# Feed-forward blocks that run on into each other, with the adaLN products cut into pieces

### Which function is being tuned?

```python
def adaln_params(cond, w_ada, b_ada):
    m = jax.nn.silu(cond) @ w_ada + b_ada          # 1024 -> 9 x 1024
    ...

def swiglu(h, w_gu, w_dn):
    a, u = jnp.split(h @ w_gu, 2, axis=-1)
    return (jax.nn.silu(a) * u) @ w_dn

def trunk_layer(x, mod, lp, k_ctx=None, v_ctx=None):
    sh1, sc1, g1, sh2, sc2, g2, sh3, sc3, g3 = mod
    h = modulate(rms_norm(x, lp['g_ff1']), sh1, sc1)
    x = x + 0.5 * g1 * swiglu(h, lp['w_ff1_in'], lp['w_ff1_out'])
    h = modulate(rms_norm(x, lp['g_mix']), sh2, sc2)
    ...                                             # projections, pooling, attention, merge
    x = x + g2 * (merged @ lp['w_out'])
    h = modulate(rms_norm(x, lp['g_ff2']), sh3, sc3)
    x = x + 0.5 * g3 * swiglu(h, lp['w_ff2_in'], lp['w_ff2_out'])
```

### What does the change do?

The two nested loops over blocks and steps become one loop over (block, tile). The down products of a block's last tile now stand between the gate and up products of the next block's first tile. The adaLN units from 12 on are no longer multiplied behind the block: in steps 1 to 3 of blocks 1 to 8 one unit is done per step, its two output pieces of eight small matmuls each ahead of the third and the seventh down product. Each piece takes a bank of the ring of the down products and is added to its bias by one VectorE instruction. The gate and up units are given back after the last gate and up products, the down unit one step into the next block.

```diff
-    for b in range(NBLK):
-        for step in range(ntt + 1):
...
+    items = [(b, step) for b in range(NBLK) for step in range(ntt)]
+    prev = None
+    for cur in items + [None]:
+        b, step = cur if cur else (NBLK, 0)
+        first, last = which == 0 and b == 0, b >= NBLK - 1
...
+        riders = []
+        if which == 0 and 0 < b < 9 and 1 <= step <= 3:
+            riders = [(12 + 3 * (b - 1) + step - 1, bb) for bb in range(2)]
...
+        for m in range(8):
+            if m == 4 and cur:
+                gate_up(1)
+                pump(2)
+            if riders and m in (2, 6):
+                u, bb = riders.pop(0)
+                o.put("adap", u, bb, bank=rings["DN"].next())
+                if bb == 1:
+                    o.give_back("ada", u)
+            if prev:
+                o.put("dn", which, prev[0], tiles[prev[1]], m, bank=rings["DN"].next())
...
+        if cur and step == ntt - 1:
+            o.give_back("ffg", which, b)
+            o.give_back("ffu", which, b)
...
+        if prev and prev[1] == ntt - 1:
+            o.give_back("ffd", which, prev[0])
...
-        elif which == 0 and 12 + 3 * (b - 1) < 36:
-            us = range(12 + 3 * (b - 1), 15 + 3 * (b - 1))
-            bank = rings["C"].next()
-            ada_order(o, us, bank)
-            o.put("adaev", us[0], 3, bank=bank)
...
+            def adap(u, bb):
+                b = BANK["adap", u, bb]
+                take_bank(b, sig["mod"], ADA_AT[u, bb])
+                unit_landed(q, ("ada", u))
+                w = unit_view(("ada", u))
+                for kc in range(8):
+                    mm = e.matmul(bank_ap(b)[:, 0:2], lhsT=w[:, kc, bb * 128:(bb + 1) * 128], rhs=CONDB[:, kc, :],
+                                  start=kc == 0, stop=kc == 7)
+                mm.then_inc(sig["adap"], 1)
...
+            def adap(u, bb):
+                k = 2 * u + bb
+                q.wait_ge(sig["ld_bada"], 16)
+                q.wait_ge(sig["adap"], after("adap", u, bb))
+                e.tensor_scalar(out=MODT[:, k, :], in0=bank_ap(BANK["adap", u, bb])[:, 0:2],
+                                scalar1=BADA[:, k:k + 1], scalar2=None, op0=ALU.add).then_inc(sig["mod"], 1)
```

More of the change, by code:

```diff
@@ L269, in ff_order @@
     ntt = len(tiles)
-    for b in range(NBLK):
-        first = b == 0 and which == 0
-        last = b == NBLK - 1
-        for step in range(ntt + 1):
[L274 to L281, removed]
-                    bank = rings["C"].next()
[L283 to L305, removed]
-        elif which == 0 and 12 + 3 * (b - 1) < 36:
-            us = range(12 + 3 * (b - 1), 15 + 3 * (b - 1))
-            bank = rings["C"].next()
-            ada_order(o, us, bank)
-            o.put("adaev", us[0], 3, bank=bank)
-        if which == 0 and b == 9:
-            for i in range(3, 9):
-                o.put("der", i)
@@ new lines, in ff_order, with gate_up @@
+    items = [(b, step) for b in range(NBLK) for step in range(ntt)]
[3 more added lines that the diff above has]
+        first, last = which == 0 and b == 0, b >= NBLK - 1
+        while side and side[0][0] <= step and not last:
+            pump(1)
+        riders = []
+        if which == 0 and 0 < b < 9 and 1 <= step <= 3:
+            riders = [(12 + 3 * (b - 1) + step - 1, bb) for bb in range(2)]
+        def gate_up(jj):
+            o.put("gu", which, b, tiles[step], jj, bank=(rings["A"].next(), rings["A"].next()))
+        if cur:
+            gate_up(0)
+            pump(3)
+            if first and step + 1 < ntt:
+                run_all(norm_order(o, NORMS[step + 1], rings["B"]))
+            if first and step == 1:
+                bank = rings["C"].next()
+                ada_order(o, range(8, 12), bank)
+                o.put("adaev", 8, 4, bank=bank)
+                o.put("der", 2)
+        for m in range(8):
[9 more added lines that the diff above has]
+                o.put("dn", which, prev[0], tiles[prev[1]], m, bank=rings["DN"].next())
+                if which == 1 and prev[0] == NBLK - 1:
+                    o.put("out", tiles[prev[1]], m)
+                pump(3 if last else 2)
+        if cur and step == ntt - 1:
+            o.give_back("ffg", which, b)
+            o.give_back("ffu", which, b)
+        if prev and which == 0 and prev[0] == NBLK - 1:
+            t = tiles[prev[1]]
+            if t < 4:
+                o.put("spill", t)
+            side.append((prev[1], norm_order(o, NORMS[5 + t], rings["B"], gap=4)))
+        if prev and prev[1] == ntt - 1:
+            o.give_back("ffd", which, prev[0])
+            if which == 0 and prev[0] == 0:
+                o.put("mixconst")
+            if which == 0 and prev[0] == 9:
+                for i in range(3, 9):
+                    o.put("der", i)
+        prev = cur
@@ L529 @@
     "sq_a sq_p sq_v stat ln rstd sc_v sc_p xn_a xn_v "
-    "ada mod der gate up sil hb dn y "
+    "ada adap mod der gate up sil hb dn y "
     "qk qsq qst qln qrs qn kcast v vst vb "
@@ L687, in xnview @@
             return XN[:, c, t0:t0 + n]
-        SQ_AT, SC_AT, MOD_AT, PS_AT = {}, {}, {}, {}
+        SQ_AT, SC_AT, MOD_AT, PS_AT, ADA_AT = {}, {}, {}, {}, {}
         cnt = Count()
@@ L703, in build_program @@
                 PS_AT[st] = cnt.add("ps")
+            elif st[0] == "adaev":
+                k = cnt.add("ada")
+                for u in range(st[1], st[1] + st[2]):
+                    ADA_AT[u, 1] = k
+            elif st[0] == "adap":
+                ADA_AT[st[1:]] = cnt.add("ada")
         ADA_GROUPS = [st[1:] for st in o.steps if st[0] == "adaev"]
@@ L734, in unit_done @@
             if tag[0] == "ada":
-                return sig["ada"], after("ada", tag[1])
+                if tag[1] < 12:
+                    return sig["ada"], after("ada", tag[1])
+                return sig["adap"], after("adap", tag[1], 1)
             if tag[0] in ("ffg", "ffu"):
@@ L822, in ada @@
                 if u == group:
-                    take_bank(b, sig["mod"], after("adaev", group, units))
+                    take_bank(b, sig["mod"], ADA_AT[u, 1])
                 q.wait_ge(sig["condb"], 1)
@@ L1055, in wo @@
                 mm.then_inc(sig["wom"], 1)
-            do = dict(ada=ada, stat=stat, gu=gu, dn=dn, qk=qk, qkn=qkn, v=v, phalo=phalo, p=p, pmix=pmix, cs=cs,
+            do = dict(ada=ada, adap=adap, stat=stat, gu=gu, dn=dn, qk=qk, qkn=qkn, v=v, phalo=phalo, p=p, pmix=pmix, cs=cs,
                       cpv=cpv, cturn=cturn, ls=ls, lpv=lpv, lturn=lturn, gate=gate, br=br, wo=wo)
@@ L1238, in adaev @@
                 ev.then_inc(sig["mod"], 1)
+            def adap(u, bb):
[4 more added lines that the diff above has]
+                                scalar1=BADA[:, k:k + 1], scalar2=None, op0=ALU.add).then_inc(sig["mod"], 1)
             def der(i):
                 src = MODT[:, i * 8:(i + 1) * 8, :]
-                q.wait_ge(sig["mod"], next(after("adaev", g, n) for g, n in ADA_GROUPS if g <= 4 * i + 3 < g + n))
+                q.wait_ge(sig["mod"], ADA_AT[4 * i + 3, 1])
                 if i % 3 == 0:
@@ L1471, in wo @@
                                        op0=ALU.mult, op1=ALU.add).then_inc(sig["wo"], 1)
-            do = dict(sq=sq, sc=sc, mod=mod, adaev=adaev, der=der, gu=gu, dn=dn, mixconst=mixconst, qkn=qkn,
+            do = dict(sq=sq, sc=sc, mod=mod, adaev=adaev, adap=adap, der=der, gu=gu, dn=dn, mixconst=mixconst, qkn=qkn,
                       vones=vones, v=v, ppad=ppad, phalo=phalo, p=p, psum=psum, pedge=pedge, pdiff=pdiff, cpv=cpv,
```

### What did one profiled run look like?

How to read it: one execution, slowest core, us unless ns; L and a number is a source line. 1 busy time by engine, 2 the same in 40 slices (tenths; PEclk the granted TensorE clock), 3 DMA queues, 4 the chain that set the end, 5 groups by cost and what they waited for, 6 DMA issues and landing times.

```text
span 1678.4 us, 25279 instructions; the slowest of 8 cores (1673.0 to 1678.4 us)
## 1 busy us (share of the span) xinstructions
PE 1517.8 (90%) x8548; PEld 693.4 (41%) x8548; DVE 948.3 (57%) x1646; ACT 493.0 (29%) x739; POOL 159.1 (9%) x235
## 2 busy tenths in 40 slices
PE   1679999999999996688888998999999999999998
PEld 1234444444444442233444444444334444444443
DVE  2256566555675565455546564455466666666666
ACT  2551111101111016665746566044421011111110
POOL 2231000000000013300000000021200000000000
PEclk9889999999999998799999899999999999999999
DMA  9905432344323422347325265574222222222005
GB/s 176 246 10 92 76 55 41 56 76 76 53 41 58 76 70 109 88 88 170 66 58 136 86 139 128 121 170 76 51 38 38 38 38 38 38 39 38 13 1 201
DMA packets 35786, 134.68 MB, mean 80 GB/s; under 512 B 5072, under 2 KB 5200, under 8 KB 33616
## 3 DMA queue, kind: packets, MB, share of 16 engines
q0 software_dynamic: 22560, 79.88, 29.3%
q1 hardware_dynamic: 13104, 53.18, 9.4%
HBM read 191.95 MB, written 20.97 MB: 127 GB/s over the span
## 4 chain that ended last, share of the span: by engine, by line
PE 79%; DVE 6%; DMA 5%; issue 4%; ACT 4%; POOL 1%; DVEq 0%; ACTq 0%; POOLq 0%; SPq 0%
PE ps L815 48%; PE ps L864 18%; PE ps L1053 3%; DMA arena<-wts 3%; PE ps L1042 3%; DVE arena L1271 3%; PE ps L896 2%; PE ps L842 1%; ACT arena L1097 1%; PE ps L988 1%; PE ps L1011 1%; DMA arena<-xin 1%; DVE arena L1215 1%; POOL arena L1503 1%; DMA arena<-ebias 1%
## 5 line engine op out<-in xcount | busy, mean ns | idle before, releaser
L815 PE MATMUL ps<-arena 128*128 128x512 bf16 (+1 forms) x4096 | 919.2, 378 | 24.5 <-DMA arena<-wts 6.9
L815 PEld LDWEIGHTS ps<-arena 128*128 128x128 bf16 x4096 | 403.7, 100 | 485.8 <-issue 71.5
L1271 DVE SCALAR_TENSOR_TENSOR arena<-ps,arena 128x512 f32<-128x512 f32 (+1 forms) x792 | 512.6, 713 | 6.5 <-PE ps L864 6.1
L864 PE MATMUL ps<-arena 128*128 128x512 bf16 (+1 forms) x1584 | 381.2, 370 | 42.0 <-DVE arena L1271 23.7
L1108 ACT ACTIVATE arena<-ps 128x512 f32<-128x512 f32 (+1 forms) x198 | 113.5, 574 | 861.4 <-PE ps L815 861.3
L1263 DVE TENSOR_TENSOR arena<-arena,ps 128x512 bf16<-128x512 f32 (+1 forms) x198 | 130.3, 658 | 413.8 <-PE ps L815 386.9
L864 PEld LDWEIGHTS ps<-arena 128*128 128x128 bf16 x1584 | 144.0, 98 | 250.1 <-issue 114.6
L1488 POOL DMA_DIRECT2D arena<-wts x150 | 80.3, 540 | 1234.6 <-PE ps L815 1003.4
L1097 ACT ACTIVATE arena<-arena 128x512 bf16<-128x512 f32 (+1 forms) x108 | 80.4, 776 | 43.2 <-DVE arena L1215 23.3
L1215 DVE TENSOR_TENSOR arena<-arena 128x512 f32<-128x512 f32 (+1 forms) x92 | 60.9, 683 | 52.3 <-ACT arena L1088 36.1
L1173 ACT ACTIVATE arena<-ps 128x1024 bf16<-128x1024 f32 (+2 forms) x96 | 76.6, 829 | 20.6 <-PE ps L988 20.4
(11 more groups left out here) (85 smaller groups left out, 655.6 us busy)
## 6 DMA issues: line engine op xcount, KB each, us to landing
arena<-wts POOLq DMA_DIRECT2D x150, 512.0 KB, 8.1
arena<-xin SPq DMA_DIRECT2D x8, 1024.0 KB, 13.4
xspill<-arena SPq DMA_DIRECT2D x4, 2048.0 KB, 6.7
arena<-xspill SPq DMA_DIRECT2D x4, 2048.0 KB, 15.3
yoT<-arena SPq DMA_DIRECT2D x32, 256.0 KB, 2.1
arena<-ebias SPq DMA_DIRECT2D x12, 640.0 KB, 4.7
arena<-ebias SPq DMA_DIRECT2D x8, 768.0 KB, 4.9
nkT<-arena SPq DMA_DIRECT2D x8, 256.0 KB, 2.5
```

What stands on the lines that cost most here:

```text
L815: mm = e.matmul(bank_ap(b)[:, 0:n], lhsT=w[:, kc, cs], rhs=xnview(kc, t), start=kc == 0, stop=kc == 7)
L864: mm = e.matmul(bank_ap(bk)[:, 0:n], lhsT=w[:, jj, m * 128:(m + 1) * 128], rhs=HB[:, HB_TURN[which, b, t] % 2, jj, 0:n], start=jj == 0, st ...
L1271: e.scalar_tensor_tensor(out=xview(m, t), in0=bank_ap(BANK["dn", which, b, t, m])[:, 0:n], scalar=DER[:, 6 * which + 2, m, cond:cond + 1], ...
```

### How long did it take before?

| what | value |
|---|---|
| time, median of 3 (lowest to highest) | 1683.85 us (1682.64 to 1684.1) |
| the profiled execution's own time | 1680.3 us |
| its span, slowest core | 1678.4 us |
| TensorE (PE) busy | 1517.8 us, 90% |
| VectorE (DVE) busy | 948.3 us, 57% |
| ScalarE (ACT) busy | 493.0 us, 29% |
| share of PE in the chain that ended last | 79% |
| PE waiting in down products for VectorE's adds | 23.7 us, 30 times |
| PE waiting in adaLN products for the same adds | 8.8 us, 8 times |
| granted TensorE clock, mean of the slowest core | 0.962 |

### Did it help?

The kernel now needs 2.3% less time.

The changed kernel takes 1645.03 us (1643.34 to 1646.48), the kernel before beside it 1683.24 us: ratio 0.9774, 95% interval 0.9759 to 0.9790, 38.2 us less. In three executions further down (two of four of the kernel with the second half alone changed, one of four of the one with the pieces first) the cores of one die, once of both, ran at a lower granted clock and took some per cent longer, and ratios and times leave these out.

A forecast was written before the change was run, and what follows sets the result against it. TensorE was taken to set the pace in both feed-forward halves, with VectorE slower at block ends. Gains of 40.8 us less 9.6 and 1.7 gave 29.5 us saved, so 1654 us, range 1642 to 1668.

The forecast's parts named there:

- ten block ends of the second half go: Second feed-forward half: TensorE's waits for VectorE behind the down products go, 1.54 us per end, 15.4 us for ten.
- nine later block ends of the first half go: First feed-forward half: eight ends losing 2.93 us each make 23.4 us, a ninth without adaLN about 2.0; these go.
- The bank wait: Down groups with an adaLN piece: fourth down product waits for the first one's bank, 0.2 us, 48 times, 9.6 us lost.
- The step on the first block: First block's end: an up unit's weights are awaited anyway; the old tail hid there, the new one follows, 1.7 us lost.
- The rival that was named: Down unit's load: if two loads together take 16 us, nine blocks wait 4 us each, about 1690 us; slower 0.04.

### Why was the prediction right?

The main cause of the 38 us: at a block's end TensorE no longer waits for VectorE to empty four banks in turn. These waits were worth 43.8 us of the profiled executions: in the first half a block without adaLN work takes 46.68 us joined and took 48.74 unjoined, 2.06 us; the eight ends with adaLN work lost another 8.8 us in the batch's wait for the same adds (a batch is the 48 small adaLN matmuls of a block, a piece eight of them); in the second half an end lost 1.6 us. With the second half alone joined the kernel took about 1667.8 us against 1681.78. With the batch cut into pieces but no block joined it took 1673.98, with the blocks joined as well 1645.03, so joining alone is worth about 29 us. A second gain came unforeseen: 10.7 us of slow TensorE clock behind the old block ends went with them. The pieces and the first block's end gave 17.8 us back.

Of the 35.1 us between the two spans (1678.4 and 1643.3), step by step; the first half has ten joined ends, the first block's, eight with adaLN work and one more without:

| step of the prediction | forecast us | measured us |
|---|---|---|
| ten block ends of the second half go | 15.4 | 16.5 |
| nine later block ends of the first half go, the batch's wait among them | 25.4 | 27.3 (9 x 2.06 + 8.8) |
| a piece makes the fourth down product wait for a bank, 48 times | -9.6 | -13.0 (48 x 0.27) |
| the end of the first block | -1.7 | -4.8 (2.06 - 6.9) |
| the clock (not in the sum) | 0 | 10.7 |
| all between and ahead of the joined blocks | 0 | -1.6 (the rest) |
| sum | 29.5 | 35.1 |

- The block ends were read rightly: the time lost at one block's end in the trace, times the number of ends.
- The bank wait (the piece takes one of four banks, so the fourth down product waits for the first one's) was right in its mechanism and mis-sized: 0.2 us was forecast, 0.27 measured. Of the 0.2 some 0.15 stood for the signal from VectorE to TensorE, a figure for which the prediction showed no row; afterwards the trace has about 0.17 us from the end of the add to the load of the next weights. Moving the piece ahead of the first down product, where its bank comes free early, took 1632.25 us, ratio 0.9704 against 0.9774 with the piece in the middle.
- The step on the first block failed: it held that the kernel before already waits there for the weights of the up products (the up unit), so that only the joined tail, 1.7 us, would come on top. It did not wait there; its weight waits of gate and up products, 6.9 us on the page, lie before 50 us. Behind the first block the 48 matmuls ran on from 138.57 in 10.52 us. The old tail was just long enough to cover the load, and the joined block uncovers it: 4.22 us of wait, and then some matmuls at half clock. This block takes 6.9 us more than the later ones, 4.8 net of the tail's waits that went.
- What the sum left out altogether is the clock. The prediction priced every matmul at full clock; yet after five of the eight block ends with adaLN work the kernel before ran the next 48 matmuls in 11.9 to 13.3 us instead of 10.52, with a granted clock of 0.78 to 0.88 over that stretch (0.50 in the first 5 us behind the first batch). The page could not show it: its slices of 42 us read 9 there, which is 0.90 or more. The end that was read for the prediction was one of the three without it.
- So that the time lies inside the range is in part luck. With the clock's 10.7 us, and the pieces and the first block as cheap as forecast (6.5 us less than measured), the kernel would have taken about 1638.5 us, below the range of 1642 to 1668: two errors of opposite sign met.
- The cause of the slow clock is the old block end as a whole: idle times for the adds and, right behind them, 1.2 us of matmuls with two columns. Both were taken away one at a time. With the blocks joined and the batch kept whole, all eight blocks ran at 1.00 on every core and the kernel took 1631.71 us; with the batch cut up and the block ends left as they were, at 1.00 on every core too, it took 1673.98 us against 1681.78 before. Either cure is enough, and the change applied both. Which of the waits it takes, those in the tail or the 0.90 to 1.29 us right ahead of the batch, no run separates.
- The rival that was named, a block's down weights that come late because they are asked for with 12 instead of 18 us to spare, did not happen: the later blocks all take 49.50 us to within 0.01, and the one late unit, at the first block's end, was that of the up products.

The Trainium skill, "TensorE: Matmul & The Clock Gate", section "A second HAM failure mode: psum-queue depth-cycling", describes a kernel whose clock goes up and down because TensorE idles briefly between groups while it cycles through PSUM banks. This case's trace agrees in part: the idles for banks belong to the cause (0.28 us each between down products, then 0.90 or 1.29), but alone, in the kernel with the batch cut up and at the ten ends of the second half, they left the clock at 1.00.

### What carries over to other kernels?

Where one engine empties what another fills, put the next stage's products between the last ones of this stage: an end at which the slower engine paces the faster costs its wait each time, and may cost clock behind it. Before cutting a batch of small matmuls into pieces, ask which bank each piece takes and which product must then wait; here the uncut batch in a joined block, or the piece placed ahead of the group, was 13 us better than the piece in the middle. And price a block by several periods of the trace with their granted clock, not by one.

### What did the hardware show unexpectedly?

A batch of 48 small matmuls between wide ones costs 1.20 us, 25 ns each, and the granted clock stays at 1.00; the tail's waits for banks (0.28 us each, about 2 us per end by the block times) leave it at 1.00 as well. With both in a row, 2 us of waits in the tail, 0.90 to 1.29 us of wait before the batch and the batch itself, the granted clock fell behind five of eight block ends to the lower of its levels (1.2 of 2.4 GHz) for a part of the next 48 matmuls. Behind the first block's 4.22 us wait for weights the trace of the changed kernel shows 0.50 over the eight matmuls that follow. Its other seven cores waited 1.60 to 3.63 us there: behind waits of 1.60, 1.63 and 2.49 us the eight matmuls took 1.89 us, behind 2.72 to 3.63 us they took 2.33 to 3.50. The ends with and without slow clock show the same instructions, and other cores have it behind other ends: on core 1 of the kernel before the 48 matmuls took 10.52, 10.52, 10.52, 13.14, 12.02, 10.52, 10.52 and 13.09 us. Why one end is hit and the next isn't stays open.
